# Second-layer context keys and values: the first token tile's taken mid-pass, the second tile's as unsplit products

**Trace summary.** One profiled execution on the slowest core, in us unless ns is written; L12 is line 12 of the kernel. 1 busy time (PEld: TensorE's weight loads), 2 busy tenths in 40 slices (PEclk: granted clock), 3 DMA queues, 4 the chain that ended last, 5 costly groups with the idle time before them and its releaser, 6 DMA issues.

```text
span 3063.0 us, 33317 instructions
## 1 busy us (share of the span) xinstructions
PE 2321.0 (76%) x11404; PEld 1344.8 (44%) x11404; DVE 1862.3 (61%) x4473; ACT 1232.7 (40%) x3357; POOL 861.9 (28%) x790
## 2 busy tenths in 40 slices
PE   6998998777779997856555778768998865555555
PEld 4787896444336653412111344237898521111111
DVE  3228645776565555479776554446854786666654
ACT  4216533345643324343444333244643343333333
POOL 0000002333233333334444434310000344444442
PEclk8999998989989998977777999879999977778777
DMA  6631346989999999999999999952153999999996
GB/s 270 233 124 35 111 163 247 413 348 421 421 421 417 420 421 405 421 365 381 420 421 421 403 421 421 421 216 105 34 181 126 390 387 421 421 421 422 422 422 271
DMA packets 139705, 1011.33 MB, mean 330 GB/s; under 512 B 15632, under 2 KB 15760, under 8 KB 17168
## 3 DMA queue, kind: packets, MB, share of 16 engines
q0 software_dynamic: 112032, 810.08, 64.2%
q1 hardware_dynamic: 27216, 196.45, 16.6%
q10 hardware_dynamic: 288, 2.69, 0.2%
HBM read 1008.10 MB, written 1.05 MB: 329 GB/s over the span
## 4 chain that ended last, share of the span: by engine, by line
PE 43%; DMA 31%; DVE 15%; ACT 6%; POOL 3%; issue 3%; ACTq 0%; POOLq 0%; SPq 0%; DVEq 0%
DMA att<-experts_in,att 29%; PE ps L1265 13%; DVE att L2457 5%; PE ps L611 4%; PE ps L613 4%; PE ps L612 4%; PE ps L1126 4%; POOL att L1877 3%; PE ps L1175 2%; PE ps L911 2%; DVE ring_lo L1924 2%; DMA ring<-stream_in 2%; ACT wt_hi L1372 1%; ACT att L1670 1%; PE ps L877 1%
## 5 line engine op out<-in xcount | busy, mean ns | idle before, releaser
L1265 PE MATMUL ps<-att 128*64 128x512 f32 x3072 | 976.2, 769 | 637.3 <-ACT att L1670 637.2
L1877 POOL DMA_INDIRECT att<-experts_in,att x768 | 851.5, 1109 | 1735.0 <-PE ps L1265 1145.5
L2457 DVE CUSTOM_DVE_ANT_0 att<-att 128x1024 f32<-128x1024 f32 x768 | 932.7, 1225 | 643.7 <-DMA att<-experts_in,att 639.8
L1265 PEld LDWEIGHTS ps<-att 128*64 128x64 f32 x3072 | 222.7, 161 | 1273.8 <-ACT att L1670 926.4
L1663 ACT ACTIVATE att<-att 128x1 f32<-128x1 f32 x768 | 154.6, 201 | 1006.0 <-DVE att L2457 1004.8
L1924 DVE TENSOR_TENSOR ring_lo<-ring,wt_hi 128x2048 fp32r<-128x2048 f32 x68 | 155.8, 2292 | 240.3 <-ACT wt_hi L1372 240.2
L1670 ACT ACTIVATE att<-const,att 128x64 f32<-128x64 f32 x768 | 267.1, 348 | 72.3 <-ACT att L1665 2.2
L1665 ACT ACTIVATE att<-att 128x1 f32<-128x1 f32 x768 | 226.1, 294 | 25.0
L1372 ACT ACTIVATE wt_hi<-ring 128x2048 fp32r<-128x2048 f32 x68 | 129.8, 1910 | 160.9 <-PE ps L613 86.5
L611 PE MATMUL ps<-h,wt_hi 128*128 128x256 f32 (+1 forms) x360 | 113.6, 316 | 14.1 <-DVE ring_lo L1924 7.6
L1867 POOL DMA_DIRECT2D att<-bias_in x16 | 8.9, 556 | 393.7 <-DVE stat L2122 373.6
(11 more groups left out here) (255 smaller groups left out, 3673.4 us busy)
## 6 DMA issues: line engine op xcount, KB each, us to landing
ring<-stream_in SPq DMA_DIRECT2D x183, 1024.0 KB, 8.2
att<-experts_in,att POOLq DMA_INDIRECT x768, 12.8
att<-bias_in POOLq DMA_DIRECT2D x16, 256.0 KB, 2.9
spare<-stream_in SPq DMA_DIRECT2D x3, 1024.0 KB, 7.1
x<-x_in ACTq DMA_DIRECT2D x1, 2048.0 KB, 8.6
out<-att SPq DMA_DIRECT2D x1, 1024.0 KB, 3.9
const<-const_in ACTq DMA_DIRECT2D x1, 576.0 KB, 10.7
att<-lambda_in SPq DMA_DIRECT2D x1, 256.0 KB, 9.7
```

The costliest lines, as they stand in the source:

```text
L1265: last = mm(ps[HALF * s:HALF * (s + 1), d, :], diag[:, (m + s) % DIAGS, :], rows[:, (m + s) % SLOTS, D + 512 * d:D + 512 * (d + 1)], start ...
L1877: nc.gpsimd.indirect_dma_start(out=rows[:, m % SLOTS, :], out_offset=None, in_=experts_in, in_offset=bass.IndirectOffsetOnAxis(ap=index[:, ...
L2457: v.tensor_tensor_reduce(out=u_row, in0=u_row, in1=dup[:, n // HK, n % 2, :], scale=1.0, scalar=0.0, op0=ALU.mult, op1=ALU.add, accum_out= ...
```

**Timings so far.**

- time, median of 3 runs: 3066.49 us (3065.45 to 3068.71)
- span of the profiled execution: 3063.0 us
- TensorE busy: 2321.0 us, 76%
- VectorE busy: 1862.3 us, 61%
- ScalarE busy: 1232.7 us, 40%
- GpSimd busy: 861.9 us, 28%
- HBM over the span: 329 GB/s
- chain that ended last: PE 43%, DMA 31%, DVE 15%, ACT 6%

**Task.**

```python
for l in range(DEPTH):                                   # DEPTH = 2
    h  = rms_norm(x,  g_norm1[l]) * (1.0 + sc1)  + sh1
    hc = rms_norm(xc, g_norm1[l]) * (1.0 + sc1c) + sh1c
    lat = project_heads(h,  w_in[l], rope)               # queries, keys, values, gates
    con = project_heads(hc, w_in[l], None)
    # the latent queries attend to the keys and values of lat and of con, in three mixers
    x = x + gt1 * merge_branches(lat, ya, yb, yc, ...)
    h2 = rms_norm(x, g_norm2[l]) * (1.0 + sc2) + sh2
    x = x + gt2 * peer_ffn(h2, ...)                      # 128 expert rows of u and v per token
    if not last:                                         # layer 1 needs only keys and values of con
        xc = xc + gt1c * merge_branches(con, ya_c, yb_c, yc_c, ...)
        h2c = rms_norm(xc, g_norm2[l]) * (1.0 + sc2c) + sh2c
        xc = xc + gt2c * peer_ffn(h2c, ...)
return rms_norm(x, g_final)
```

**Modification.** The update of context's first tile moves from the end of the second pass to pick 130. Norm 4 takes 384 columns, the latent tokens and those of that tile, and proj_lat forms the tile's keys and values beside the latent ones from the weights it has in the ring; they wait in spare buffers (early_keys, early_v) and GpSimd copies them to their places after the pass. After the pass, norm 5 and proj_second cover only the second tile, 128 tokens, in plain fp32 products, with no splitting of the nine pairs. The ticks of proj_lat take 104 picks up to the pass's end instead of 96.

```diff
...
-RUN_TILES = [4, 0, 2, 2]
+RUN_TILES = [4, 0, 3, 1]
...
-             + spread(124, (NORM_TICKS, 14), (proj_ticks(LAT_1), 96), (UPDATE_TICKS, 10)),
+             + spread(130, (UPDATE_TICKS, 5), (NORM_TICKS, 13), (proj_ticks(LAT_1), 104)),
...
-    QKV_AT.append(run(RUN_PAIRS[CTX_1], "dense", again=first + FIRST_KEY // 2))
+    QKV_AT.append(run(RUN_PAIRS[CTX_1], "raw", again=first + FIRST_KEY // 2))
...
+        h1_first = mod_row[:, :, :].rearrange("p g (c t) -> p (g c) t", t=P)
+        h1_second = words(0, DC * P).rearrange("p (c t) -> p c t", c=DC)
+        early_keys = spare[:, 0:(NU - FIRST_KEY) * P].rearrange("p (u t) -> p u t", t=P)
+        early_v = spare[:, 1152:1280], spare[:, 1280:1792], early_wide[:, :]
...
-            return [(0, 0, T), (8, 0, N_LAT), (0, N_LAT, T), (16, N_LAT, T), (32, 0, N_LAT), (48, N_LAT, T),
+            return [(0, 0, T), (8, 0, N_LAT), (0, N_LAT, T), (16, N_LAT, T), (40, 0, N_LAT + P), (48, N_LAT + P, T),
...
@@ -767,14 +773,22 @@
                             pe.wait_ge(h_ready, 4 * DC + c + 1)
                         last = mm(ps[:, 2 + i % 2, 0:N_LAT], raw_slot(p0, i * DC + c), h1_plain[:, c, :],
                                   start=(c == 0), stop=(c == DC - 1))
+                    if i >= FIRST_KEY:
+                        for c in range(DC):
+                            last = mm(ps[:, 2 + i % 2, N_LAT:N_LAT + P], raw_slot(p0, i * DC + c), h1_first[:, c, :],
+                                      start=(c == 0), stop=(c == DC - 1))
                     last.then_inc(proj_done, 1)
                     while turn < len(ROPED) and ROPED[turn] < i:
                         rotate(1, turn, 4)
                         turn += 1
                     yield
...
+                for t in range(3):
                     for c in range(DC):
...
                 for w in range(2):
                     if w == 0:
+                        pe.wait_ge(proj_copied, PROJ0[LAT_1] + NU)
                         pe.wait_ge(roped, 2 * len(ROPED))
                     else:
                         pe.wait_ge(v_copied, V0[LAT_1] + 1)
...
-                        for t in range(2):
-                            last = mm(ps[:, 4 + 2 * w + t, :], h1_plain[:, c, tile_of(t)],
+                        for t in range(3):
+                            last = mm(ps[:, 4 + 2 * w + t if t < 2 else 2 + w, :], token_tile(c, t),
                                       ring[:, p % RING, (c % 4) * 512:(c % 4 + 1) * 512],
                                       start=(c == 0), stop=(c == DC - 1))
...
-            def proj(e):
-                p0, first = QKV_AT[e], RUN_UNIT[e]
-                n = 5
-                hi, lo = h1_ctx
-                turn = len(ROPED)
+            def proj_second():
+                p0, count = QKV_AT[CTX_1], NU - FIRST_KEY
                 for c in range(DC):
-                    pe.wait_ge(h_ready, n * DC + c + 1)
+                    pe.wait_ge(h_ready, 5 * DC + c + 1)
                     for i in range(ABREAST):
                         if c == 0 and i % 2 == 0:
-                            wait_dense(p0 + i // 2)
-                        last = mm3(ps[:, key_unit_bank(i), 0:N_LAT], dense_slot(p0, i * DC + c), (hi[:, c, :], lo[:, c, :]),
-                                   c == 0, c == DC - 1)
+                            wait_pair(pe, p0 + i // 2)
+                        last = mm(ps[:, key_unit_bank(i), 0:P], raw_slot(p0, i * DC + c), h1_second[:, c, :],
+                                  start=(c == 0), stop=(c == DC - 1))
                         if c == DC - 1:
                             last.then_inc(proj_done, 1)
-                for i in range(ABREAST, NU - first):
+                for i in range(ABREAST, count):
                     if i % 2 == 0:
-                        wait_dense(p0 + i // 2)
-                    pe.wait_ge(proj_copied, PROJ0[e] + (i - 3 if i < ABREAST + 2 else i - 1))
+                        wait_pair(pe, p0 + i // 2)
+                    pe.wait_ge(proj_copied, PROJ0[CTX_1] + (i - 3 if i < ABREAST + 2 else i - 1))
                     for c in range(DC):
-                        last = mm3(ps[:, key_unit_bank(i), 0:N_LAT], dense_slot(p0, i * DC + c), (hi[:, c, :], lo[:, c, :]),
-                                   c == 0, c == DC - 1)
+                        last = mm(ps[:, key_unit_bank(i), 0:P], raw_slot(p0, i * DC + c), h1_second[:, c, :],
+                                  start=(c == 0), stop=(c == DC - 1))
                     last.then_inc(proj_done, 1)
-                    while turn < len(ROPED) and ROPED[turn] < i:
-                        rotate(1, turn, 4)
-                        turn += 1
-                    yield
-                for t in range(2):
+                for c in range(DC):
+                    last = mm(ps[:, 6, 0:P], h1_second[:, c, :], raw_slot(p0, count * DC + c),
+                              start=(c == 0), stop=(c == DC - 1))
+                last.then_inc(v_done, 1)
+                q0 = p0 + (count + 1) // 2
+                for w in range(2):
                     for c in range(DC):
-                        last = mm3(ps[:, 6, t * P:(t + 1) * P], (hi[:, c, t * P:(t + 1) * P], lo[:, c, t * P:(t + 1) * P]),
-                                   dense_slot(p0, (NU - first) * DC + c), c == 0, c == DC - 1)
-                last.then_inc(v_done, 1)
-                while turn < len(ROPED):
-                    rotate(1, turn, 4)
-                    turn += 1
-                yield
-                q0 = p0 + (NU - first + 1) // 2
-                for w in range(2):
-                    if w == 0:
-                        pe.wait_ge(roped, 2 * len(ROPED))
-                    else:
-                        pe.wait_ge(v_copied, V0[e] + 1)
-                    for c in range(DC):
+                        p = q0 + 2 * w + c // 4
                         if c % 4 == 0:
-                            wait_dense(q0 + 2 * w + c // 4)
-                        for t in range(2):
-                            last = mm3(ps[:, 4 + 2 * w + t, :],
-                                       (hi[:, c, t * P:(t + 1) * P], lo[:, c, t * P:(t + 1) * P]),
-                                       wide_slot(q0 + 2 * w, c), c == 0, c == DC - 1)
-                            if c == DC - 1:
-                                last.then_inc(v_done, 1)
+                            wait_pair(pe, p)
+                        last = mm(ps[:, 4 + w, :], h1_second[:, c, :], ring[:, p % RING, (c % 4) * 512:(c % 4 + 1) * 512],
+                                  start=(c == 0), stop=(c == DC - 1))
+                        if c == DC - 1:
+                            last.then_inc(v_done, 1)
                         if c == 3:
                             last.then_inc(v_half_done, 1)
-                        if c % 2 == 1:
-                            yield
-                yield
...
@@ -915,6 +910,8 @@
                 pe.wait_ge(proj_copied, PROJ0[4] if l else PROJ0[1])
                 pe.wait_ge(roped, (l + 1) * len(ROPED))
                 pe.wait_ge(v_copied, V0[4] if l else V0[1])
+                if l == 1:
+                    pe.wait_ge(early_moved, 4)
...
@@ -1241,8 +1238,10 @@
 
                 t = 2 * r + tt
                 pe.wait_ge(acc_copied, 2 * t + 2)
-                if r == 1:
+                if r == 1 and tt:
                     pe.wait_ge(v_copied, V0[CTX_1])
+                if r == 1 and tt == 0:
+                    pe.wait_ge(sides_found, 16)
                 if r == 2:
...
@@ -1312,11 +1311,11 @@
 
                 yield from tokens(1, 1)
                 yield from update(0, 1)
-                pe.wait_ge(x_ready, 32)
+                yield from update(1, 0)
+                pe.wait_ge(x_ready, 40)
                 yield from sums(4)
                 yield from idle(NORM_TICKS - 4)
                 yield from proj_lat()
-                yield from update(1, 0)
...
@@ -1342,7 +1341,7 @@
             gather(1, picks_of_context(), behind_ctx())
             at_once(update(1, 1))
             at_once(sums(5))
-            at_once(proj(CTX_1))
+            proj_second()
...
+                    last = nc.scalar.activation(feature(1, 0, i), ps[:, 2 + i % 2, 0:N_LAT], ACT.Copy,
+                                                scale=HD ** -0.5 if name[1] == "q" else 1.0)
+                    if i >= FIRST_KEY:
+                        last = nc.scalar.activation(early_keys[:, i - FIRST_KEY, :], ps[:, 2 + i % 2, N_LAT:N_LAT + P], ACT.Copy)
+                else:
+                    last = nc.scalar.activation(feature(1, 1, FIRST_KEY + i)[:, tile_of(1)], ps[:, key_unit_bank(i), 0:P], ACT.Copy)
+                last.then_inc(proj_copied, 1)
...
-                        split(d0 + i // 2 + 1)
-                    yield
-                for k in range(9):
-                    if k % 2 == 0:
-                        split(d0 + (count + 1) // 2 + 1 + k // 2)
-                    yield
+            def proj_second():
```

(145 more changed lines are left out.)

2 lines of the change are left out of this document (removed).

**Predicted.** DMA was taken to bound the second gather pass, with all 84.1 us behind it on the path. Projection -29, norm -6 and tail +4 sum to -31 us; +3 for late picks and -3 for weight pairs: 3035 us, range 3023 to 3049.

**After the run.** Faster: a run takes 1.1% less time than it did.

| | before | changed |
|---|---|---|
| time, median of 4 runs each | 3065.97 us (3062.1 to 3068.71) | 3032.57 us (3027.84 to 3034.53) |
| ratio to before | | 0.989, 95% interval 0.9873 to 0.9907 |
| span of the profiled execution | 3063.0 us | 3026.0 us |
| VectorE busy | 1862.3 us | 1837.7 us |
| TensorE busy | 2321.0 us | 2316.9 us |

The kernel is 33.4 us faster. TensorE's busy time hardly changes, so the work was moved rather than saved.

The account below looks back on a forecast made before the run.

Parts of the forecast that it names:

- Projection, about 29 us to go: Behind the second gather pass: products fall from some 63 us to 34.4 us, unsplit and for the second tile only.
- Norm and splits ahead of it, about 6 us: Ahead of the projection: norm 5 at half the columns halves 6.9 us of sums, its splits go; about 6 us saved.
- Tail, some 4 us longer: Between projection and attention: a value copy and two merge splits now stand before h_lat, adding some 4 us.
- +3 us for late picks: In the second gather pass: longer proj_lat key ticks nearly fill TensorE, so some picks come late; +3 us allowed.
- -3 us for weight pairs that leave it: In the second gather pass: repeated weight pairs start later and partly leave the pass, giving back about 3 us.
- The strongest other side, 3075 us if TensorE set the pace: Last 104 picks: TensorE, not DMA, paces, so 34 us plus waits show; about 3075 us; chance of slower 0.03.

**Why the prediction was right.**

The prediction said 3035 us, faster, within 3023 to 3049 us; measured were 3032.57 us, from 3065.97.

**Main cause.** The stage between the second gather pass and the attention, where every piece lies on the path, shrank from 84.1 to 52.0 us, 32.1 of the 37.0 us between the two profiled spans (the medians lie 33.4 us apart), because half of context's tokens left it for a pass that DMA paces, and because the other half's products were of a form whose price follows its columns and which waits for no split. With seven eighths of the moved products left out the pass took 669.1 us where the changed kernel's took 668.2, and the kernel 3030.6 us, within the changed kernel's interval: the moved products cost nothing that can be measured.

**It takes both parts.** With unsplit products alone and both tiles behind the pass, the kernel took 3065.25 us, no gain: a plain product of 256 columns costs 0.43 us, a split one 3 x 0.12 = 0.36 us, by the spacing of its records at full clock. With the first tile moved but the second tile's products split, it took 3072.8 us, no gain either. Halving the columns takes a plain product from 0.43 to 0.22 us, but a split one even at full clock only from 0.36 to 3 x 0.11 = 0.33 us, and those narrow split products ran at a granted clock of 0.50, 3 x 0.21 = 0.64 us each. With the split keys at 256 columns, so that the clock was at 0.83 to 1.00, that kernel took 3053.55 us: with the clock kept up the moved tile alone gives some 12 us, about a third of the gain. From there to the changed kernel it is 21 us; by the profiled executions the stage is 24.1 us longer, of which 17.2 are in the products (6.8 us of idle time for splits, the rest the products themselves) and 7.7 ahead of them, with a norm twice as wide that starts later. The prediction went straight from 63 us of split products for two tiles to 34.4 us of plain ones for one, and priced neither part alone. Its sum was right; a reader who took either part as the whole gain would be wrong.

**Projection, about 29 us to go.** Measured: from 61.0 to 33.9 us, 27.1 us. Both ends were close: 34.4 us forecast for the new products, and 63 us for the old ones where they took 61.0 us up to the tail. The Trainium skill, in "FP8 and Floating Point Precision", section "TensorE Precision Notes", says that true fp32 takes four passes through the array. The trace agrees: 13.75/16 = 0.86 us for 512 columns at full clock is four times 512 columns at 2.4 GHz (0.85 us).

**Norm and splits ahead of it, about 6 us.** From 16.6 to 2041.43 - 2030.69 = 10.7 us: 5.9 us. The total was right, and in part by luck: half of the 6.9 us of sums was to go, and 1.9 us went (5.0 us are left, 2033.91 to 2038.93, at a granted clock of 0.50). The sums start 1.8 us sooner after the pass, and what follows them is 2.1 us shorter. With the early products formed twice, where the clock was at 1.00 from 2040 to 2050 us, the same sums took 3.6 us.

**Tail, some 4 us longer.** From 6.4 us (2110.37 to 2116.80) to 7.3 us (2075.37 to 2082.69): 0.9 us longer. This term was mis-sized by 3 us. About 2 of them are a matter of where the tail begins: it was read as 4.5 us, from the subtraction of the last split on, when ScalarE's 1.92 us of the same split lay on the path too, and the 63 us above held those 2 us. Counted from the subtraction it grew by 2.8 us, where 4 were forecast.

**The pass, +3 us for late picks and -3 us for weight pairs that leave it.** Both terms were wrong, and cancelled, which is luck. The pass took 668.4 us before and 668.2 after, with TensorE at 94 us of 100 where it had been at 79. No weight pair left the pass: from 1362 to 2033 us both kernels issued 15 loads of 1 MB into the ring, beside 244 gathers. So nothing was given back, and no cost of late picks shows either.

**The strongest other side, 3075 us if TensorE set the pace.** It was the right thing to fear, at twice the load: with every early product formed twice, TensorE was busy all of 1850 to 1950 us, DMA fell from 421 to 391 GB/s, the pass grew by 11.5 us and the kernel took 3039.74 us, 7 us more than the changed kernel. Even that is far from 3075 us.

**What to carry to other kernels.**

Work that stands alone between two stages is worth moving under a stage that DMA paces, and the room there can be read from TensorE's busy share in the very stretch; it lasted to 94 us in 100 here. When the width of a product changes, price its form again: three split parts were the cheaper form at 256 columns and the dearer one at 128. A part that gives nothing alone may still carry the gain together with another, so test a change of two parts with each part undone.

**What the runs showed of the hardware.**

Split (fp32r) records start 0.12 us apart at 256 columns and 0.11 us at 128, both at full clock: below 256 columns they hardly get cheaper. At a granted clock of 0.50 both widths were spaced by 0.21 us: the narrow ones in the kernel with narrow split products, the wide ones in the kernel before, at 2070 us.

Full occupation didn't bring TensorE's clock up. In the kernel with narrow split products the granted clock stood at 0.50, the 1.2 GHz level, from 2050 to 2100 us, with TensorE busy 10.00 of 10 us in three of these five windows, and with plain products ahead it was at 1.00 until TensorE was idle for 3.8 us, and then at 0.50 for 30 us. Plain products of the same width, in the changed kernel, were at 0.71 from 2040 to 2050 us and at 1.00 from there on; split keys of 256 columns reached 0.99 within 15 us, and after an idle stretch of 3.8 us they were at 1.00 again from 2080 us. The Trainium skill, in "TensorE: Matmul & The Clock Gate", section "What's actually happening", says that the slow state is the default and that activity releases it. The rows of the plain and of the wide products agree; those of the narrow split ones don't, though the engine shows as busy throughout, and there the measurement decides. What in these products makes the difference is open: their busy share is the same, and no run here changed anything but width and form.
